# Six output tiles of a projection in two parts: the convolution half inside the attention, the attention half in the loop behind it

## The edit

For tiles 2 to 7, the four convolution blocks leave the loop. They are computed inside the attention, in 24 pieces: one quarter of the positions (256 columns) of one tile each, 12 matmuls, at the attention units listed in FILL_AT. A piece takes a bank of the ring of three; VectorE adds the piece of x to it, and the sum is stored to DRAM. After the attention these sums are loaded in the place of x. The six tiles of the loop take 24 matmuls each, and half of their weights are loaded and split there.

```diff
+FILLED = 2
+FILL_UNITS = 6
+FILL_PARTS, FILL_W = 4, T // 4
+FILLS = FILL_PARTS * FILL_UNITS
+FILL_AT = dict(zip((2, 3, 4, 5, 6, 7, 8, 9, 10, 11, 12, 13, 15, 17, 19, 21, 23, 25, 27, 29, 31, 48, 50, 52), range(FILLS)))
+assert len(FILL_AT) == FILLS and FILLED + FILL_UNITS <= N_OUT
...
+for at_unit in range(NU_END + 1):
+    if at_unit in FILL_AT:
+        F_OF[FILL_AT[at_unit]] = t_items()
+    for at_step in steps_behind(at_unit) if at_unit < NU_END else range(NS, END):
+        if at_step - TURN_LAG in LAST_OF:
+            O_OF[LAST_OF[at_step - TURN_LAG]] = t_items()
+        if at_step in VALUES_AT:
+            V_OF[at_step] = t_items()
+        if at_step < NS:
+            T_OF[at_step] = t_items()
...
+        fill_hi = sb("fill_hi", [P, 2, BANK], F32R)
+        fill_at = -(-nc.sbuf_base // 32) * 32
+        fill_raw = sb("fill_raw", [P, 2, BANK])
+        fill_lo = nc.alloc_sbuf_tensor_at("fill_lo", [P, 2, BANK], F32R, offset=fill_at)
+        fill_x = sb("fill_x", [P, 2, FILL_W])
...
+        def is_filled(n):
+            return isinstance(n, int) and OUT0 + FILLED <= n < OUT0 + FILLED + FILL_UNITS
+
+        def unit_cols(n):
+            return slice(0, 4 * P) if is_filled(n) else slice(0, KT * P)
...
-            sp.dma_start(raw[:, slot, :], src).then_inc(unit_in[slot], 16)
+            cols = unit_cols(n)
+            sp.dma_start(raw[:, slot, cols], src[:, cols]).then_inc(unit_in[slot], 16)
...
-            nc.scalar.activation(wh[:, slot, :], raw[:, slot, :], ACT.Copy).then_inc(unit_hi, 1)
+            cols = unit_cols(n)
+            nc.scalar.activation(wh[:, slot, cols], raw[:, slot, cols], ACT.Copy).then_inc(unit_hi, 1)
...
-            nc.vector.tensor_tensor(wl[:, slot, :], raw[:, slot, :], f32(wh[:, slot, :]), ALU.subtract)\
+            cols = unit_cols(n)
+            nc.vector.tensor_tensor(wl[:, slot, cols], raw[:, slot, cols], f32(wh[:, slot, cols]), ALU.subtract)\
...
+        part_dram = nc.dram_tensor("with_convolution", (FILL_UNITS, P, T), F32).ap()
...
+            def fill_cols(quarter):
+                return slice(quarter * FILL_W, (quarter + 1) * FILL_W)
+
+            def load_fill(e):
+                sp.dma_start(fill_raw[:, e % 2, :], w_units[OUT0 + FILLED + e][:, 4 * P:]).then_inc(fill_w_in[e % 2], 16)
+
+            load_fill(0)
+            load_fill(1)
+            for f in range(FILLS + 1):
+                e, quarter = divmod(f, FILL_PARTS)
+                if f and quarter == 0 and e < FILL_UNITS - 1:
+                    sp.wait_ge(tr_ready, F_OF[f - 1] + 1)
+                    load_fill(e + 1)
+                if f < FILLS:
+                    if f > 1:
+                        sp.wait_ge(fill_out, 16 * (f - 1))
+                    sp.dma_start(fill_x[:, f % 2, :], xT[FILLED + e][:, fill_cols(quarter)]).then_inc(x_in[f % 2], 16)
+                if f:
+                    e, quarter = divmod(f - 1, FILL_PARTS)
+                    sp.wait_ge(t_used, F_OF[f - 1] + 1)
+                    sp.dma_start(part_dram[e][:, fill_cols(quarter)], fill_x[:, (f - 1) % 2, :]).then_inc(fill_out, 16)
+
             sp.wait_ge(pv_done, NS)
             load(sp, OUT0 + 1, 0, 0, 0)
             load(sp, OUT0 + 2, 0, 0, 0)
+            sp.wait_ge(fill_out, 16 * FILLS)
             for k in range(KT):
-                sp.dma_start(F1[:, X1 + k, :], xT[k]).then_inc(x1_in, 16)
+                filled = FILLED <= k < FILLED + FILL_UNITS
+                sp.dma_start(F1[:, X1 + k, :], part_dram[k - FILLED] if filled else xT[k]).then_inc(x1_in, 16)
...
+            def fill_split(e):
+
+                act.wait_ge(fill_w_in[e % 2], 16 * (e // 2 + 1))
+                if e > 1:
+                    act.wait_ge(tr_ready, F_OF[FILL_PARTS * (e - 1) - 1] + 1)
+                nc.scalar.activation(fill_hi[:, e % 2, :], fill_raw[:, e % 2, :], ACT.Copy).then_inc(fill_hi_ready, 1)
+
+            fill_split(0)
...
+            def fill_split(e):
+
+                dve.wait_ge(fill_hi_ready, e + 1)
+                nc.vector.tensor_tensor(fill_lo[:, e % 2, :], fill_raw[:, e % 2, :], f32(fill_hi[:, e % 2, :]), ALU.subtract)\
+                    .then_inc(fill_lo_ready, 1)
+
+            def fill_add(f):
+
+                x = fill_x[:, f % 2, :]
+                dve.wait_ge(x_in[f % 2], 16 * (f // 2 + 2))
+                dve.wait_ge(tr_ready, F_OF[f] + 1)
+                nc.vector.tensor_tensor(x, PS[:, T_BANK + F_OF[f] % T_RING, 0:FILL_W], x, ALU.add).then_inc(t_used, 1)
+
+            fill_split(0)
...
+                if U in FILL_AT:
+                    fill_add(FILL_AT[U])
...
+                if U in FILL_AT and FILL_AT[U] % FILL_PARTS == 1 and FILL_AT[U] + FILL_PARTS < FILLS:
+                    fill_split(FILL_AT[U] // FILL_PARTS + 1)
...
+            def fill(f):
+
+                e, quarter = divmod(f, FILL_PARTS)
+                at = F_OF[f]
+                pe.wait_ge(fill_lo_ready, e + 1)
+                if at < T_RING:
+                    pe.wait_ge(v_lo, VALUES_DONE)
+                else:
+                    pe.wait_ge(t_used, at - T_RING + 1)
+                out, cols = PS[:, T_BANK + at % T_RING, 0:FILL_W], slice(quarter * FILL_W, (quarter + 1) * FILL_W)
+                for k in range(4):
+                    w_h, w_l = (w[:, e % 2, k * P:(k + 1) * P] for w in (fill_hi, fill_lo))
+                    nc.tensor.matmul(out, w_h, m_hi(4 + k)[:, cols], start=k == 0, stop=False)
+                    nc.tensor.matmul(out, w_h, m_lo(4 + k)[:, cols], start=False, stop=False)
+                    last = nc.tensor.matmul(out, w_l, m_hi(4 + k)[:, cols], start=False, stop=k == 3)
+                last.then_inc(tr_ready, 1)
+
+            pe.wait_ge(mc_lo, CONV_T)
...
+                if U in FILL_AT:
+                    fill(FILL_AT[U])
...
-                    unit_matmuls(pe, OUT0 + 2, 3, i, k, out_pair(OUT0 + 2 + k), m_hi, m_lo, order)
+                    unit_matmuls(pe, OUT0 + 2, 3, i, k, out_pair(OUT0 + 2 + k), m_hi, m_lo, range(4))
...
-    nc = bacc.Bacc("TRN2", target_bir_lowering=False, num_devices=1)
+    nc = bacc.Bacc("TRN2", target_bir_lowering=False, num_devices=1, dynamic_dma_scratch_size=4096)
```

More of the change, by code:

```diff
@@ L158 @@
 VALUES_AT = (30, 33)
[L161 to L168, removed]
 BLOCK_LAG, UNIT_LAG, WEIGH_LAG = 2, 8, 3
@@ L184, in steps_behind, with t_items @@
     return out
+FILLED = 2
[4 more added lines that the diff above has]
+assert len(FILL_AT) == FILLS and FILLED + FILL_UNITS <= N_OUT
+T_OF, O_OF, V_OF, F_OF = {}, {}, {}, {}
+def t_items():
+    return len(T_OF) + len(O_OF) + len(V_OF) + len(F_OF)
+for at_unit in range(NU_END + 1):
[8 more added lines that the diff above has]
+            T_OF[at_step] = t_items()
 def widths(n):
@@ L403, in hybrid_layer @@
                                                              sem("diag_ready"), sem("rb_ready"))
-        h_ready, h_hi_ready, h_even_ready, h_lo_ready = (sem("h_ready"), sem("h_hi_ready"), sem("h_even_ready"),
+        h_hi_ready, h_even_ready, h_lo_ready = (sem("h_hi_ready"), sem("h_even_ready"),
                                                          sem("h_lo_ready"))
@@ L410, in hybrid_layer @@
         qkv_ready = sem("qkv_ready")
-        gt_ready, gexp_ready, gates_ready = sem("gt_ready"), sem("gexp_ready"), sem("gates_ready")
+        gt_ready, gexp_ready = sem("gt_ready"), sem("gexp_ready")
         pos_in, posb_ready, kcs_ready = sem("pos_in"), sem("posb_ready"), sem("kcs_ready")
@@ L419, in hybrid_layer @@
         ot_copied, inv_ready, coef_ready = sem("ot_copied"), sem("inv_ready"), sem("coef_ready")
-        es_ready, ec_ready, cmp_den, cmp_ready = sem("es_ready"), sem("ec_ready"), sem("cmp_den"), sem("cmp_ready")
-        vl_hi, vl_lo = sem("vl_hi"), sem("vl_lo")
+        es_ready, ec_ready, cmp_ready = sem("es_ready"), sem("ec_ready"), sem("cmp_ready")
+        vl_hi = sem("vl_hi")
         osq_ready, on_ready, ot_ready, ma_hi, ma_lo = (sem("osq_ready"), sem("on_ready"), sem("ot_ready"),
                                                        sem("ma_hi"), sem("ma_lo"))
+        fill_w_in, fill_out = [sem("fill_w_in0"), sem("fill_w_in1")], sem("fill_out")
+        fill_hi_ready, fill_lo_ready = sem("fill_hi_ready"), sem("fill_lo_ready")
         x1_ready, x1sq_ready, acc1_ready = sem("x1_ready"), sem("x1sq_ready"), sem("acc1_ready")
@@ L440, in hybrid_layer @@
         down_done, down_added = sem("down_done"), sem("down_added")
-        x2sq_ready, acc2_ready, og_ready, out_ready = (sem("x2sq_ready"), sem("acc2_ready"), sem("og_ready"),
-                                                       sem("out_ready"))
+        x2sq_ready, acc2_ready, out_ready = sem("x2sq_ready"), sem("acc2_ready"), sem("out_ready")
         def at(base, coef, i, k):
@@ L1558, in over_compressed @@
                 cols = slice(CMP * GROUP, (CMP + 1) * GROUP)
-                nc.vector.tensor_reduce(den[:, i % 2, cols], E_C[:, ROWS[n] % 3, :, :], AX.X, ALU.add).then_inc(cmp_den, 1)
-                dve.wait_ge(cmp_den, ROWS[n] + 1)
```

(2 more changed lines are left out.)

## The computation

```python
o_attn = nsa_attention(q, k_cmp, v_cmp, ..., gates)           # 512 wide
o_conv = b_g * causal_dwconv(c_g * u, conv_mix_w[l])          # 512 wide
x = x + jnp.concatenate([rmsnorm(o_attn, g_a), rmsnorm(o_conv, g_c)], axis=-1) @ w_out[l]
h2 = rmsnorm(x, norm_ffn_g[l])
...
```

## Baseline

| | us |
|---|---|
| median of 3 runs | 1361.13 (1360.51 to 1362.46) |
| the profiled execution | 1361.74 |
| its span in the profile | 1359.9 |
| TensorE matmul (PE) busy | 1277.6 (94%) |
| VectorE (DVE) busy | 919.7 (68%) |
| ScalarE (ACT) busy | 580.1 (43%) |
| GpSimd (POOL) busy | 592.2 (44%) |

### One profiled run, no edit

One profiled execution on the slowest core, in us unless ns is written; L12 is line 12 of the kernel. 1 busy time (PEld: TensorE's weight loads), 2 busy tenths in 40 slices (PEclk: granted clock), 3 DMA queues, 4 the chain that ended last, 5 costly groups with the idle time before them and its releaser, 6 DMA issues. The chain is left out here.

```text
span 1359.9 us, 16935 instructions
## 1 busy us (share of the span) xinstructions
PE 1277.6 (94%) x6106; PEld 1038.2 (76%) x6106; DVE 919.7 (68%) x1255; ACT 580.1 (43%) x1056; POOL 592.2 (44%) x512
## 2 busy tenths in 40 slices
PE   7999999988878899899997899999999999999996
PEld 5788888875657577778886688888888887888885
DVE  6444443167787888745358988888898887756665
ACT  6211121057767787633254333333333333644541
POOL 0776400046566656500045866776676653000211
PEclk9999999989899999999998999999999999999998
DMA  5576412000000000053211232332222336966653
GB/s 225 203 271 247 166 47 93 1 20 1 1 1 1 1 1 1 1 201 124 79 45 63 85 116 88 114 116 86 96 98 101 116 103 222 340 202 183 193 178 127
DMA packets 55933, 148.22 MB, mean 109 GB/s; under 512 B 5856, under 2 KB 6368, under 8 KB 54240
## 3 DMA queue, kind: packets, MB, share of 16 engines
q1 hardware_dynamic: 47776, 111.72, 23.7%
q0 software_dynamic: 8080, 35.50, 7.2%
HBM read 107.32 MB, written 40.11 MB: 108 GB/s over the span
## 5 line engine op out<-in xcount | busy, mean ns | idle before, releaser
L531 PE MATMUL PS<-R,wh 128*128 128x512 f32 x560 | 222.6, 397 | 11.3 <-DVE wl L523 11.3
L532 PE MATMUL PS<-R,wh 128*128 128x512 f32 x560 | 219.7, 392 | 0.0
L2155 PE MATMUL PS<-R,wh 128*128 128x512 f32 x480 | 188.6, 393 | 12.6 <-DVE wl L1664 8.4
L2157 PE MATMUL PS<-R,wl 128*128 128x512 f32 x480 | 187.6, 391 | 0.0
L2156 PE MATMUL PS<-R,wh 128*128 128x512 f32 x480 | 187.6, 391 | 0.0
L535 PE MATMUL PS<-R,wl 128*128 128x512 f32 x560 | 173.7, 392 | 0.0
L924 POOL TENSOR_TENSOR F<-F,factor 128x640 f32<-128x640 f32 (+7 forms) x128 | 136.1, 1086 | 4.1
L531 PEld LDWEIGHTS PS<-R,wh 128*128 128x128 f32 x560 | 106.4, 190 | 35.0 <-DVE wl L523 12.1
L532 PEld LDWEIGHTS PS<-R,wh 128*128 128x128 f32 x560 | 106.2, 190 | 22.5 <-issue 0.7
L535 PEld LDWEIGHTS PS<-R,wl 128*128 128x128 f32 x560 | 106.0, 189 | 22.4
L2169 PE MATMUL PS<-R,wh 128*128 128x512 f32 x308 | 120.6, 392 | 1.0 <-DVE R L1754 1.0
(11 more groups left out here) (232 smaller groups left out, 2603.1 us busy)
## 6 DMA issues: line engine op xcount, KB each, us to landing
raw<-in_w_units SPq DMA_DIRECT2D x55, 512.0 KB, 3.6
F<-gated SPq DMA_DIRECT2D x77, 256.0 KB, 4.0
W<-in_w_units POOLq DMA_DIRECT2D x11, 1024.0 KB, 7.7
weight_sums<-W POOLq DMA_DIRECT2D x11, 1024.0 KB, 4.8
raw<-weight_sums SPq DMA_DIRECT2D x44, 256.0 KB, 4.0
F<-in_w_units SPq DMA_DIRECT2D x20, 512.0 KB, 4.5
gated<-F SPq DMA_DIRECT2D x33, 256.0 KB, 2.1
raw<-in_w_units SPq DMA_DIRECT2D x33, 256.0 KB, 2.9
```

The lines of the kernel that those rows point to most:

```text
L531: nc.tensor.matmul(out, w_h, hi(kt)[:, cols], start=first, stop=False)
L532: nc.tensor.matmul(out, w_h, lo(kt)[:, cols], start=False, stop=False)
L2155: nc.tensor.matmul(out, w_h, operand(name, k, 0), start=fresh and k == 0, stop=False, skip_group_check=not fresh)
L2157: last = nc.tensor.matmul(out, w_l, operand(name, k, 0), start=False, stop=k == 3, skip_group_check=not fresh)
```

## Timing with the edit

Run time went down by 0.99%.

The changed kernel takes 1347.49 us (median of 4 runs, 1346.71 to 1348.17), the kernel before 1360.82 us on the same chip (4 runs, 1359.76 to 1362.46). The ratio is 0.9901, with a 95% interval of 0.9886 to 0.9917: 13.3 us or 1% faster. The profiled execution took 1347.67 us and its span is 1345.8 us, 14.1 us less than before.

The account below looks back on a forecast made before the run. TensorE was taken to bound the projection's loop. 33 us saved in the loop, 33 paid in the attention, 16 recovered and 6 lost made it 10 us faster: 1351 us, range 1337 to 1367.

Parts of the forecast that it names:

- windows in which TensorE was busy 42 of 50 us: First third of the attention, where most pieces lie: PE busy 41.9 and 41.0 of 50 us, 17 us idle in 100.
- the place around 335 us: In the attention: TensorE runs there without a gap, so a piece is paid in full, about 1.4 us.
- 33 us saved, 2 of them lost: Projection's loop: 144 matmuls of 0.227 us go, 33 us; 2 us deducted because VectorE's work per tile takes about as long.
- 33 paid, 16 recovered, 4 lost, 21 in all: Attention: 24 pieces of 1.4 us cost 33 us, idle time returns 15 to 18, additions and held bank lose 4.
- Idle time that is hidden under the modelled ends of matmuls: Attention's first third: a little more TensorE idle time than the 17 us in 100 shown; no separate size given.
- The 4 us for VectorE's additions and the ring: Attention: 24 additions of about 0.4 us on busy VectorE, plus time a ring bank is held, some 4 us.
- The way to the other side: Attention: each piece stalls the chain from scores to turns, costing 1.9 us, 46 in all; loop returns 30; 1377 us; slower: 0.18.

## Review

### Why the prediction was right, and what it missed

**The main cause.** Half of six output tiles, 33 us of TensorE by the prediction, moved from a loop in which TensorE waits for nothing into an attention in which it stands still at times. That was right, and it is where the 13.3 us come from: with the shorter loop alone and everything else as before, the kernel took 1328.9 us instead of 1361.5 (32.6 us less), and adding the 24 pieces, 36 us of TensorE work, cost only 16.3 us (1331.2 to 1347.5 us, both with the small scratch). The rest of the pieces' work went mostly into time in which TensorE had waited, for exponentials, gates and ScalarE's copies: between units 2 and 32, where 21 of the 24 pieces stand, its idle time fell from 13.6 to 3.5 us. Two runs show it from other sides. With three matmuls in a piece instead of twelve, and x loaded early, 25.5 us of matmuls less made the kernel only 8.4 us faster, or some 12 if the longer waits of the short pieces for a bank are added back. And moved to where TensorE waits less, the same pieces cost 11.6 us more.

**The place of the pieces decides.** The prediction argued from windows in which TensorE was busy 42 of 50 us, and said that where it runs without a gap a piece is paid in full. With the same pieces moved to the second head group, at every second unit from 54 on, the kernel took 1359.1 us instead of 1347.5. At units 2 to 13 a piece of 1.5 us lengthened the attention by 0.59 us, at units 64 to 100 by 1.21 us, not quite in full. The prediction named the place around 335 us as one where a piece is paid in full, and that came out: by the starts of the units, the two pieces nearest to it, at units 17 and 19, cost 1.5 us each.

**The loop: 33 us saved, 2 of them lost.** From its first to its last addition the stretch fell by 32.2 us (66.6 to 34.5). 144 matmuls of 0.227 us are 32.7 us, so half a microsecond was lost and not 2: addition, square, accumulation and splits of a tile follow each other in 5.28 us, just inside the tile's 5.45 us of TensorE, and TensorE ran through the loop without a gap. The prediction had seen that the two are nearly equal, and priced it too high.

**The attention: 33 paid, 16 recovered, 4 lost, 21 in all.** It grew by 17.2 us in the profile. The 33 and the 16 were both too low. A piece is 1.5 us, not 1.4, which makes 36 us of work. And more than 16 us was recovered, about 19 by these numbers (36 less 17.2). The busy time of the profile explains only a part: in units 2 to 31 PE shows 13.6 us idle before (76.4 less 62.8) and 3.5 us after (90.8 less 87.3), 10 us by that reading, while 21 pieces with 31.5 us of work lengthened the stretch by 14.4 us, so 17 us were absorbed. The other 7 us are not explained by a run. Idle time that is hidden under the modelled ends of matmuls is one candidate, as the prediction said. TensorE's clock is another: before, it stood at 1.2 GHz for 17.1 us of that stretch, behind idle times (granted clock 0.89); with the pieces for 6.8 us (0.96). Half of the difference would be 5 us, but other profiles speak for less: four kernels without a piece in that stretch stood at 1.2 GHz for 20.5 to 23.9 us there, longer than the kernel before, and it took them 0.8 us less all the same.

**The 4 us for VectorE's additions and the ring.** For the length of the additions nothing is to be seen: with one column instead of 256, 6 us of VectorE less, the kernel took 1347.55 us, as long as with the whole, to within a microsecond or two. The ring's part stays open. With whole pieces TensorE stood 1.2 us, in one place, for the addition that frees the bank. But with pieces cut to three matmuls and x loaded early it stood 4.8 us in five places, and these pieces, 8.5 us of matmuls, still cost 7.1 us. So a piece brings something of its own beside its matmuls, as this term of the prediction says, and no run measures how much of it is left when the piece is whole.

**The way to the other side** was a stall of the whole chain at every piece, x arriving late among its reasons, for 1377 us. The stall by x exists, but doesn't decide here: VectorE stood 2.7 us for x in two places, and four buffers instead of two made the kernel 0.7 us faster, within the spread of the runs. It came out when a piece was cut to three matmuls. Then two buffers cost 3.7 us (1342.0 against 1338.3), since store and load of x, 2.0 and 2.1 us, no longer hid under 1.5 us of matmuls and the unit's own work.

**What the prediction didn't see: the small scratch.** The change also shrinks the scratch for DMA descriptors to make room for its buffers, and the prediction passed over this line. Alone in the kernel before it made it 2.7 us slower (1364.2 against 1361.5 us; ratio 1.002, 1.0007 to 1.0033). In every profile with the small scratch GpSimd stands 3 to 5 us before one store, over 350 us behind the projection; its next instructions then fall on others of VectorE's, these take 1.8 to 2.4 us instead of 0.7 to 1.3, and TensorE waits (3.3 us there in the changed kernel, 0.4 before).

**The sum.** Forecast: 33 saved, 21 paid, 2 lost, 10 faster. Measured: 32.6 saved by the loop, 16.3 paid for the pieces, 2.4 to 2.7 lost to the scratch, 13 to 14 by these and 13.3 in fact. The pieces were cheaper than forecast by 5 us, and half of that was hidden by the line that nobody counted. That the total came so near, 13 against 10, is partly luck, for errors of both signs met: the pieces' work was put 3 us too low and the scratch left out, while the recovered time less the 4 us was put nearly 7 us too low (12 against 19) and the loop's loss 1.5 us too high.

### What to carry to other kernels

Work that an early stage could do already is worth moving there when the late stage runs its engine without a gap and the early one waits; what it gains is the idle time of the very units that it stands beside, so try the placement unit by unit. Where such a piece hands data through an in-order engine, give its buffers enough depth, or a piece that was cheap becomes the pace when another limit falls. And count each line that only makes room: a smaller buffer of the runtime can cost microseconds in a stage that the change never touches.

### What was unexpected of the hardware

- With a scratch of 4096 for dynamic DMA descriptors, GpSimd stood 4.86 us (changed kernel) or 2.92 us (kernel before with that line alone) before one of its stores, the eighth of eleven, in each of eight profiles; with the default it stood 0 us before all eleven of that line, in both of two.
- Instructions of 512 columns on VectorE with both inputs in SBUF took 0.68 us alone and 1.8 to 2.4 us beside GpSimd's instructions of 512 columns.
- A stream of matmuls of 256 columns, each with its own weight load, kept a spacing of 0.118 us: at this width the loads were hidden.
- In pieces of three matmuls TensorE stood 4.8 us for a bank of PSUM to be freed, in pieces of twelve 1.0 to 1.2 us: the shorter piece met a wait that the longer one covered.
